# Prior tokens in class order, attention by residue of 4 on 448 columns a head

## What was changed

The columns of x older than the 256 newest are put in an order by residue of 4 (four classes of 192 tokens) when x is split into its two parts. So the projections deliver keys and values in class order, and consumers that need the order of time (convolution, gates, HGRN decay) read or write with a stride of 4. A head's scores then have 128 own columns, 128 prior ones, and 192 of the query's own class: 448. Queries are stored in four groups of 32, one for each residue. Heads go in pairs that share one buffer each, the own block is kept newest first, four heads' biases come as one block, and the division by the sums is done on the output with queries on the partitions, followed by one transpose a pair. In TIMELINE a pair's transposes stand ahead of the next pair's scores. The diff, cut to its core:

```diff
-FW = 3 * 428
-BACK = 1024
+OLD, NOLD = OWN + P, (PRIOR - P) // 4
+RESIDUE_OF, CLASS_OF = (0, 2, 1, 3), (3, 1, 2, 0)
+NCOL = 2 * P + NOLD
+NFW = 3 * P - 1
+FW = NFW + 32 + NOLD - 1
...
-THIRDS = [(0, 344), (344, 686), (686, 1028)]
+SPANS = [(0, OLD), (OLD, OLD + 2 * NOLD), (OLD + 2 * NOLD, NX)]
...
+        def x_parts(to, k, n):
+
+            raw, out = by_age(x_raw[k][:, OLD:NX]), by_class(to[:, k, OLD:NX])
+            rest = [(out, raw)] if n == 2 else [(out[:, b:b + 2], raw[:, b:b + 2]) for b in (0, 2)]
+            return [(to[:, k, 0:OLD], x_raw[k][:, 0:OLD])] + rest
...
             for k in range(1, KD):
                 act.wait_ge(*loaded("x", k))
-                act.activation(XH[:, k, :], x_raw[:, k, :], ACT.Copy, scale=gmix[:, k:k + 1])
+                for out, raw in x_parts(XH, k, 2):
+                    act.activation(out, raw, ACT.Copy, scale=gmix[:, k:k + 1])
...
-                dve.scalar_tensor_tensor(XL[:, k, :], x_raw[:, k, :], gmix[:, k:k + 1], XH.bitcast(F32)[:, k, :],
-                                         ALU.mult, ALU.subtract).then_inc(on("x_low"), 1)
+                link(dve, "dve_order", dve.tensor_scalar(xg[:, k, :], x_raw[k][:, 0:NXG], gmix[:, k:k + 1], None, ALU.mult))
+                for (out, raw), (high, _) in zip(x_parts(XL, k, 2), x_parts(XH.bitcast(F32), k, 2)):
+                    ins = dve.scalar_tensor_tensor(out, raw, gmix[:, k:k + 1], high, ALU.mult, ALU.subtract)
+                ins.then_inc(on("x_low"), 1)
...
+        def newest_first(ap):
+
+            return bass.AP(ap.tensor, ap.offset + P - 1, [list(ap.ap[0]), [-1, P]])
...
+        @part("turn_values", "act")
+        def _(act, c):
+            if c == 0:
+                act.wait_ge(on("prior_kd"), NPT)
+            slot_done(act, own_at("av", c))
+            act.activation(turned[:, c, :], newest_first(VT[:, c, 0:P]), ACT.Copy).then_inc(on("values_turned"), 1)
...
...
+
+        def bias_rows(h0, at, step, n):
+
+            return bass.AP(fdr.tensor, h0 * FW + at, [[step, 32], [FW, 4], [1, n]])
+
+        @part("biases", "sync")
+        def _(sp, half):
+            sp.wait_ge(on("bias_stored"), 16)
+            sp.wait_ge(*used(M_AK + 1 if half == 0 else M_AK + 3))
+            if half:
+                sp.wait_ge(on("bias_rows_in"), NBIAS)
+            for g, r in enumerate(RESIDUE_OF):
+                rows = G[half][32 * g:32 * g + 32]
+                pieces = [(0, 2 * P, r, 4)] + ([(2 * P, P, NFW + 64, 1), (3 * P, 64, NFW, 1)] if g < 2 else [(2 * P, NOLD, NFW, 1)])
+                for c, n, at, step in pieces:
+                    sp.dma_start(rows[:, :, c:c + n], bias_rows(4 * half, at, step, n)).then_inc(on("bias_rows_in"), 16)
+
+        NBIAS = 16 * 10
...
+        MAIN_TILE, REST_TILE = (1, 3, 4, 6), (2, 2, 5, 5)
 
         @part("attn_scores", "pe")
...
+        def _(pe, a):
+            if a == 0:
                 pe.wait_ge(on("hgrn_done"), 2)
                 slot_done(pe, len(SLOTS) - 1)
...
+            else:
+                pe.wait_ge(on("biased"), 2 * a)
+            for h2, pt in enumerate(HALF):
+                pe.matmul(PS[:, 2 + h2, 0:P], qT[pt, a, 0:P], newest_first(kT[pt, a, 0:P]), start=True, stop=True)
+            for h2, pt in enumerate(HALF):
+                pe.matmul(PS[:, 2 + h2, P:2 * P], qT[pt, a, 0:P], kT[pt, a, OWN:OLD], start=True, stop=True)
+            for r in range(4):
+                rows, k0 = slice(32 * r, 32 * r + 32), OLD + NOLD * CLASS_OF[r]
+                for c, n, at in ([(2 * P, P, 64), (3 * P, 64, 0)] if r < 2 else [(2 * P, NOLD, 0)]):
+                    for h2, pt in enumerate(HALF):
+                        mm = pe.matmul(PS[rows, 2 + h2, c:c + n], qT[pt, a, rows], kT[pt, a, k0 + at:k0 + at + n], start=True, stop=True)
+            mm.then_inc(on("scores"), 1)
+
+        @part("bias_masks", "pool")
+        def _(pool, half):
+
+            if half == 0:
                 pool.wait_ge(on("sample_operands"), 1)
...
+                pool.wait_ge(on("key_bias_in"), 80)
+            pool.wait_ge(on("bias_rows_in"), (half + 1) * NBIAS)
+            for h in range(4):
+                ins = pool.tensor_tensor(G[half][:, h, P:NCOL], G[half][:, h, P:NCOL], mask, ALU.add)
+                ins.then_inc(on("mask_ready"), 1)
 
         @part("attn_scores", "dve")
...
+        def _(dve, a):
+            dve.wait_ge(on("scores"), a + 1)
+            if a == 0:
                 dve.wait_ge(on("mlstm_sums"), 2)
...
+            else:
+                dve.wait_ge(on("weights_T"), a)
+            for h2 in range(2):
+                h = 2 * a + h2
+                dve.wait_ge(on("mask_ready"), h + 1)
+                dve.tensor_tensor_reduce(PB[h2], PS[:, 2 + h2, 0:NCOL], G[h // 4][:, h % 4, :], -1.0, 3e38,
+                                         ALU.add, ALU.min, negm[:, h:h + 1]).then_inc(on("biased"), 1)
 
         @part("attn_exp", "act")
...
+        def _(act, a):
+            for h2 in range(2):
+                h = 2 * a + h2
+                act.wait_ge(on("biased"), h + 1)
+                act.activation(PB[h2], PB[h2], ACT.Exp, bias=negm[:, h:h + 1], scale=-1.0, accum_out=psum_[:, h:h + 1]).then_inc(on("exps"), 1)
 
         @part("attn_T", "pe")
...
+        def _(pe, a):
+            for h2 in range(2):
+                pe.wait_ge(on("exps"), 2 * a + h2 + 1)
+                if a:
+                    pe.wait_ge(on(("weights_copied_act", "weights_copied_dve")[h2]), a)
+                for k in range(3):
+                    pe.transpose(PS[:, 4 + h2, k * P:(k + 1) * P], PB[h2][:, k * P:(k + 1) * P], ident)
+                for x in range(2):
+                    t = pe.matmul(PS[HALF[1 - x], 4 + h2, 3 * P:NCOL], PB[h2][HALF[x], 3 * P:NCOL], ident[HALF[x], HALF[x]], start=True, stop=True)
+            t.then_inc(on("weights_T"), 1)
 
         @part("attn_T", "act")
...
+        def _(act, a):
+            act.wait_ge(on("weights_T"), a + 1)
+            if a:
+                act.wait_ge(on("head_out"), a)
+            act.activation(PT[0], PS[:, 4, 0:NCOL], ACT.Copy).then_inc(on("weights_copied_act"), 1)
 
         @part("attn_T", "dve")
...
+        def _(dve, a):
+            dve.wait_ge(on("weights_T"), a + 1)
+            if a:
+                dve.wait_ge(on("head_out"), a)
+            dve.tensor_copy(PT[1], PS[:, 5, 0:NCOL]).then_inc(on("weights_copied_dve"), 1)
 
         @part("attn_values", "pe")
...
+        def _(pe, a):
+            if a == 0:
+                pe.wait_ge(on("heads_mixed"), 1)
+            if a >= 2:
+                pe.wait_ge(on("attn_mixed"), a - 1)
+            for h2 in range(2):
+                pe.wait_ge(on(("weights_copied_act", "weights_copied_dve")[h2]), a + 1)
+                h = 2 * a + h2
+                at, hs = slice(64 * h2, 64 * h2 + 64), slice(8 + 64 * h, 8 + 64 * h + 64)
+                o, w = PS[:, 6 + a % 2, at], PT[h2]
+                pe.matmul(o, w[:, 0:P], vown[:, 64 * h:64 * h + 64], start=True, stop=False, skip_group_check=True)
+                pe.matmul(o, w[:, P:2 * P], va[:, 0, hs], start=False, stop=False, skip_group_check=True)
+                for r in range(4):
+                    rows = slice(32 * r, 32 * r + 32)
+                    pe.matmul(o[rows, :], w[:, 2 * P + 32 * r:2 * P + 32 * r + 32], va[:, MAIN_TILE[CLASS_OF[r]], hs], start=False, stop=False,
+                              skip_group_check=True)
+                for r in range(4):
+                    rows, pt, c = slice(32 * r, 32 * r + 32), HALF[CLASS_OF[r] % 2], 3 * P + 32 * (r % 2)
+                    mm = pe.matmul(o[rows, :], w[pt, c:c + 32], va[pt, REST_TILE[CLASS_OF[r]], hs], start=False, stop=True, skip_group_check=True)
             mm.then_inc(on("head_out"), 1)
 
...
+        @part("attn_norm", "dve")
+        def _(dve, a):
+            dve.wait_ge(on("exps"), 2 * a + 2)
+            link(dve, "dve_order", dve.reciprocal(rl[:, 2 * a:2 * a + 2], psum_[:, 2 * a:2 * a + 2]))
+            dve.wait_ge(on("head_out"), a + 1)
+            if a >= 2:
+                dve.wait_ge(on("values_T"), a - 1)
+            dve.tensor_tensor(won[a % 2].rearrange("p (h e) -> p h e", h=2), PS[:, 6 + a % 2, 0:P].rearrange("p (h e) -> p h e", h=2),
+                              rl[:, 2 * a:2 * a + 2].unsqueeze(2).to_broadcast([P, 2, E]), ALU.mult).then_inc(on("values_scaled"), 1)
+
+        @part("attn_norm_T", "pe")
+        def _(pe, a):
+            pe.wait_ge(on("values_scaled"), a + 1)
+            pe.transpose(PS[:, 6 + a % 2, P:2 * P], won[a % 2], ident).then_inc(on("values_T"), 1)
+
+        @part("attn_norm_T", "dve")
+        def _(dve, a):
+            dve.wait_ge(on("values_T"), a + 1)
+            dve.tensor_copy(mixT[:, a, 0:P].rearrange("p (m a b) -> p b a m", a=2, b=2), PS[:, 6 + a % 2, P:2 * P].rearrange("p (b a m) -> p b a m", a=2, b=2))\
+               .then_inc(on("attn_mixed"), 1)
...
-        TIMELINE += [("attn_scores", 0), ("attn_scores", 1), ("heads_T",), ("sample_scores",), ("attn_exp", 0)]
```

(63 more changed lines are left out.)

242 lines of the change are left out of this document (84 added, 158 removed).

## The program it belongs to

```python
DILATED_PATTERNS = ((128, 1), (512, 4), (2048, 16))
QBLOCK = 128

def dilated_branch_prompt(q, k, v, rel_bias, window, dilation):
    ...
    nsub = window // dilation
    ...
    s = jnp.einsum('brnqhe,brnkhe->brnhqk', qb, kk, preferred_element_type=jnp.float32) * E ** -0.5
    a = np.arange(QBLOCK)[:, None]
    b = np.arange(2 * QBLOCK)[None, :]
    rel = QBLOCK + a - b
    band = (rel >= 0) & (rel <= nsub)
    bias = jnp.transpose(rel_bias.astype(jnp.float32)[t5_causal_bucket(np.clip(rel, 0, None) * dilation)], (2, 0, 1))
    ...
    m = jnp.max(s, axis=-1, keepdims=True)
    p = jnp.exp(s - m)
    l = jnp.sum(p, axis=-1, keepdims=True)
    o = jnp.einsum('brnhqk,brnkhe->brnqhe', p, vv.astype(jnp.float32)) / jnp.transpose(l, (0, 1, 2, 4, 3, 5))
    lse = jnp.transpose((m + jnp.log(l))[..., 0], (0, 1, 2, 4, 3))
    return from_blocks(o), from_blocks(lse)

def dilated_mixture(branches):
    outs = jnp.stack([o for o, _ in branches])
    w = jax.nn.softmax(jnp.stack([lse for _, lse in branches]), axis=0)
    return jnp.sum(w[..., None] * outs, axis=0)

def attn_prompt(q, k, v, rel_bias):
    return dilated_mixture([dilated_branch_prompt(q, k, v, rel_bias, w, d) for w, d in DILATED_PATTERNS])
```

## Where the time went without the edit

| | before |
|---|---|
| time, median of 3 runs | 480.94 us |
| span of the profiled execution | 480.9 us |
| spans of the 8 cores | 467.3 to 480.9 us |
| PE busy | 440.1 us (92%) |
| DVE / ACT / POOL busy | 194.9 / 127.2 / 41.7 us |
| share of PE in the chain that ended last | 76% |
| granted TensorE clock, 285 to 300 us | 0.78 |
| granted TensorE clock, 300 to 310 us | 0.81 |
| granted TensorE clock, 310 to 320 us | 0.83 |
| granted TensorE clock, 320 to 390 us | 1.00 |
| DMA moved | 73.72 MB, mean 153 GB/s |

### Its profile

One profiled execution on the slowest core, in us unless ns is written; L12 is line 12 of the kernel. 1 busy time (PEld: TensorE's weight loads), 2 busy tenths in 40 slices (PEclk: granted clock), 3 DMA queues, 4 the chain that ended last, 5 costly groups with the idle time before them and its releaser, 6 DMA issues.

```text
span 480.9 us, 8243 instructions; the slowest of 8 cores (467.3 to 480.9 us)
## 1 busy us (share of the span) xinstructions
PE 440.1 (92%) x3488; PEld 413.5 (86%) x3488; DVE 194.9 (41%) x460; ACT 127.2 (26%) x222; POOL 41.7 (9%) x69
## 2 busy tenths in 40 slices
PE   3699966999999999999897995999999999999994
PEld 3698965999999999999797762777899999999993
DVE  4796298861211592325686244434220100000005
ACT  3852630542111662121410023333020000000012
POOL 0000000200000110002030024331050000000000
PEclk9799998999999999999997997889999999999998
DMA  7949300005000143446241549889379988987001
GB/s 175 313 101 307 64 2 3 1 0 176 1 0 7 44 133 100 141 127 249 60 133 45 171 95 261 297 250 315 149 237 334 357 301 292 299 285 259 1 0 46
DMA packets 25912, 73.72 MB, mean 153 GB/s; under 512 B 5475, under 2 KB 9703, under 8 KB 25236
## 3 DMA queue, kind: packets, MB, share of 16 engines
q1 hardware_dynamic: 25876, 73.20, 48.0%
HBM read 71.26 MB, written 1.92 MB: 152 GB/s over the span
## 4 chain that ended last, share of the span: by engine, by line
PE 76%; DVE 11%; DMA 9%; ACT 1%; issue 1%; SPq 1%; POOL 0%; DVEq 0%
PE PS L1832 12%; PE PS L1866 12%; PE PS L399 8%; PE PS L401 8%; PE PS L400 8%; PE PS L461 5%; DMA bias_of_own_pairs<-bias_by_dist 4%; PE PS L1626 4%; PE PS L1772 3%; DMA bias_head<-bias_of_own_pairs 2%; PE PS L1601 2%; DMA x_raw<-in_x 2%; DVE hgrn_scores L1385 2%; DVE conv_k L718 1%; PE PS L639 1%; DVE wv_low L619 1%
## 5 line engine op out<-in xcount | busy, mean ns | idle before, releaser
L399 PE MATMUL PS<-wv_high,x_low 128*128 128x384 f32 (+1 forms) x168 | 55.6, 331 | 7.2 <-DVE wv_low L619 3.8
L400 PE MATMUL PS<-wv_low,x_high 128*128 128x384 f32 (+1 forms) x168 | 54.3, 323 | 0.0
L401 PE MATMUL PS<-wv_high,x_high 128*128 128x384 f32 (+1 forms) x168 | 54.2, 323 | 0.0
L1847 DVE TENSOR_TENSOR hidden<-hidden_relu 128x132 f32<-128x132 f32 x32 | 9.5, 297 | 99.7 <-ACT hidden_relu L1840 99.7
L1832 PE MATMUL PS<-x_scaled,weights 128*128 128x132 f32 x400 | 48.9, 276 | 0.0
L1832 PEld LDWEIGHTS PS<-x_scaled,weights 128*128 128x128 f32 x400 | 46.8, 190 | 0.0
L461 PE MATMUL PS<-x_own,ring 128*128 128x132 f32 (+1 forms) x320 | 41.6, 285 | 4.9 <-DVE keys L513 2.9
L400 PE MATMUL PS<-x_low,ring_high 128*128 128x342 f32 (+1 forms) x144 | 46.0, 319 | 0.0
L401 PE MATMUL PS<-x_high,ring_high 128*128 128x342 f32 (+1 forms) x144 | 46.0, 319 | 0.0
L1866 PE MATMUL PS<-hidden,weights 128*128 128x132 f32 x368 | 45.2, 276 | 0.0
L461 PEld LDWEIGHTS PS<-x_own,ring 128*128 128x128 f32 x320 | 39.4, 196 | 5.7 <-DVE keys L513 3.0
(11 more groups left out here) (389 smaller groups left out, 727.6 us busy)
## 6 DMA issues: line engine op xcount, KB each, us to landing
weights<-in_w SPq DMA_DIRECT2D x56, 512.0 KB, 6.2
ring<-in_w SPq DMA_DIRECT2D x30, 512.0 KB, 4.4
x_raw<-in_x SPq DMA_DIRECT2D x8, 514.0 KB, 10.0
late_slot<-in_w SPq DMA_DIRECT2D x8, 512.0 KB, 6.1
bias_head<-bias_by_distance SPq DMA_DIRECT2D x8, 448.0 KB, 5.7
wv_raw<-in_wv SPq DMA_DIRECT2D x2, 1536.0 KB, 11.1
ak_slot<-in_w SPq DMA_DIRECT2D x4, 512.0 KB, 8.0
cache_keys_T<-in_cache_k_T SPq DMA_DIRECT2D x1, 1792.0 KB, 8.4
```

Source lines behind the costliest of these rows:

```text
L399: pe.matmul(out, ll, rh, start=(n == 0), stop=False)
L400: pe.matmul(out, lh, rl_, start=False, stop=False)
L401: mm = pe.matmul(out, lh, rh, start=False, stop=(n == len(terms) - 1))
```

## A guess before measuring

TensorE was taken to set the pace around the change. Savings of 14.6 us in the heads, 5.5 us idle and the 1.7 us tail, 22 us together, against 3 us of gaps and 1.6 us at the start, gave 463 us, range 456 to 474.

## On the chip

Faster: a run takes 2.9% less time than it did.

The changed kernel is faster by 3%: its time is 0.9706 of the time of the kernel before, 95% interval 0.9653 to 0.9759. (The plain median of its five executions, 484.68 us, is no measure here: in three of them one die of the chip ran at a lower clock, and the ratio leaves such executions out.) The profiled execution has a span of 464.6 us against 480.9 us.

What follows compares the result with a forecast made beforehand.

Steps and rivals of the forecast that it cites:

- A head falls from 4.83 to about 3.0 us, 14.6 us in all.: Attention on TensorE: with 448 of 1024 columns, scores about 1.3 us, transposes 0.6, values 1.1; eight heads save 14.6 us.
- The biases come early and 5.5 us of idle time go.: Ahead of the first transposes: biases loaded well before the last projections remove TensorE's 5.5 us standstill.
- The tail of 1.7 us goes, and 3 us of gaps come.: Attention: product of sums (1.0 us) and VectorE tail (0.7 us) go; single buffers shared by pairs add 3 us of gaps.
- The start costs 1.6 us.: Start: each x tile's 1.29 us instruction becomes two on two engines, about 0.2 us each time, 1.6 us in all.
- The strongest way to the other side: Start and attention: stride-four reads cost 10 us or more, small matmuls let attention gain only 5.5 us: about 487 us.

## Afterwards

### Why the prediction held, and where it was off

The main cause of the measured 14.1 us is that TensorE has less to do in the attention. At full clock a head's scores, transposes and values took 4.83 us before and take 2.36 us now, 19.8 us less in eight heads. With 512 columns instead of 1024 in every part of a head, the oldest 512 prior tokens left out (the engines that add, exponentiate and copy, and the bias loads, had half the work too), the kernel before took 0.9676 of its time, 15.6 us less. That it is TensorE's work and not theirs is shown for the changed kernel: with the value products issued twice, which adds work to TensorE alone, it took 8.3 us more in that stretch on a core at full clock, as much as the added work. TensorE sets the pace there.

- *A head falls from 4.83 to about 3.0 us, 14.6 us in all.* Right in kind, too small. Transposes 0.74 us (forecast 0.6), values 1.04 (1.1), scores 0.58 (1.3). The scores are where it was off: the two full pieces were put at the 0.205 us a record that one head alone showed, but with the two heads of a pair alternating between the upper and the lower 64 rows of the array, the eight records of own and prior columns start over 0.65 us, 0.08 each, and the small ones over 0.51 us. No run tried the alternation by itself.
- *The biases come early and 5.5 us of idle time go.* The idle time went, but 5.5 us was the slowest core's; the cores had 1.5 to 7.0 us, median about 3, and the forecast put all of it down to late biases. With the early loads alone 1.5 us stayed on every core. That kernel took 5.4 us less all the same, and most of its shorter attention was clock: the median core's 10.2 us at the lower level (granted clock 0.50) became none.
- *The tail of 1.7 us goes, and 3 us of gaps come.* About right. Core 5 has 2.9 us of waits from the first scores to the MLP, of which 0.9 us for copied weights.
- *The start costs 1.6 us.* This is the step that failed. The part ahead of the attention became 7.0 us longer. The forecast charged the split only with the extra instruction, 0.2 us a tile; reads with a stride of four took 2.09 ns a column against 1.25, so that a tile needs 0.73 us more. With x back in the order of time the changed kernel took 3.5 us less. And it missed a wait altogether: the diff makes the first sigmoid of the keys wait for both convolutions, ScalarE stands for 8.9 us with TensorE's bank copies behind it, and TensorE stands for 7.0 us. With the convolution and its wait as before, the changed kernel took 5.2 us less; the strided last tap alone is 0.8 us of VectorE for each half.
- *The strongest way to the other side: strided reads at half rate cost 10 us or more, small matmuls 0.11 us each.* Its first half had the mechanism right, but 3.5 us of size, as the two engines split a tile side by side; its second half was wrong, small matmuls cost 0.02 us.

So the forecast of 463 us came close to the measured 466.8 by luck. Its terms for the attention (14.6 + 5.5 + 1.7 - 3) give 18.8 us where 21.5 were measured, 2.7 us too little: the heads gained 5.2 us more, and the median core had about 2.5 us less idle time to lose. Ahead of the attention it had 5.4 us too little of loss. The two errors have opposite signs.

The two losses, 3.5 and 5.2 us, add to more than 7.0 us, and a gap described below adds to them. Against them stands a wait that the change removed: before, VectorE stood for 5.6 us ahead of the first convolution until the own block's biases were stored. It reads, on core 5 before:

```profile
56.18 0.06 DVE L730 MEMSET conv_in<- 128x3 f32 x1 [5.56 <-DMA bias_of_own_pairs<-bias_by_dist]
```

After, VectorE goes on at 54.94 us, although its work before that ended 4.2 us later (54.83 against 50.63). That this makes up the difference was read from the traces and not tried by itself.

### What to carry to other kernels

Price a change of layout by the instructions that must read across it, not by their number: a reordering "on the way" was one more instruction a tile on each of two engines, and the strided one ran at 0.5 to 0.6 of the contiguous rate, on the path that starts the kernel. When a diff borrows a scratch buffer, look at which wait grows, and then at what stands behind that wait in the same engine's queue; here a wait of ScalarE for the second half's convolution, on which its first half did not depend, cost as much as the strided reads or more (5.2 and 3.5 us, with about 3 us of doubt on either). And when a stage's lag shrinks further on, look for the wait of the other kernel that closed it before calling the lag free.

### What the runs showed of the hardware

Strided fp32 reads: 128x768 with a stride of 16 bytes took 1.604 us on VectorE and 1.683 us on ScalarE; contiguous, 128x1028 took 1.290 and 1.143 us. That is 2.09 and 2.19 ns a column against 1.25 and 1.11. The Trainium skill, "SBUF — State Buffer", section Door 1: The DMA port swizzle, says that each access that goes on to a new 16-byte line pays a penalty; here every element is in a new line, and the trace agrees.

A gap inside a run of matmuls that waits for nothing the profile shows: in the second set of recurrent scores TensorE stops for 1.0 to 3.3 us on all eight cores of the changed kernel, 0.3 us at most before. Waits of PE on core 4 after, and on core 7 of the kernel before with its first biases loaded early:

```profile
PE PS L1406 <- issue: 3.3, 1, 3.3
```

```profile
PE PS L1366 <- issue: 2.7, 1, 2.7
```

In three other kernels with the early loads of the changed one it is 0.9 to 4.2 us. With the early loads as the only edit, the gap is 0.6 to 2.7 us; before, or with 512 columns alone, 0.3 at most; with 512 columns and early loads, which are half as large, 0.6 at most. So a gap above 0.6 us was seen only with bias loads of about 1 MB issued near that place, and it is part of the 7.0 us. The Trainium skill, "Runtime: NRT & Kernel Launch", section Instruction fetch mechanics, says that a sequencer fetches its code in blocks by a DMA queue of its own, and that this is mostly hidden. This case's trace shows such packets, and here one may not have been hidden. The DMA records of core 4 of the changed kernel, from 252 to 259 us, hold one packet of 16 KB on the instruction queue:

```profile
q8 instruction: 1, 0.02, 2.5%
```

It starts at 254.0 us and takes 2.8 us, where most such packets take 0.9 to 1.5, and TensorE stands still from 254.6 to 257.9 us. In the changed kernel and in the four runs that keep its early loads or have them alone, 40 cores in all, the gap ends 1.1 to 1.7 us after such a packet has landed. In the kernel before, the last such packet had landed 1.1 us or more ahead of the same place. So a late fetch of instructions is the likely cause. That the bias loads are what delays it is not shown.

The granted clock still falls to half in the shortened attention, on some cores and not on others: in the changed kernel core 5 has 1.00 from 285 to 325 us and needs 46.3 us from scores to MLP, core 1 has 0.50 from 300 to 315 us and 56.6 us. Core 1, windows as above:

```profile
295.00:300.00 5.00, 4.04 (x79) 3.08 (x79) 3.21 (x10) 2.95 (x7) 2.00 (x3) 0.98 1.07 338
300.00:305.00 5.00, 5.00 (x51) 3.99 (x49) 1.80 (x5) 1.32 (x4) 0.00 (x0) 0.50 0.93 318
305.00:310.00 5.00, 5.00 (x43) 4.09 (x42) 0.80 (x4) 0.64 (x2) 0.00 (x0) 0.50 1.01 332
310.00:315.00 5.00, 5.00 (x62) 3.48 (x62) 0.92 (x2) 0.54 (x1) 0.00 (x0) 0.50 1.02 362
```

The time is that of the slowest core, so these 10 us are in it. What decides which core falls was not found.
